# Five layer norms: two opening column groups side by side, the root's spread between their low parts, residuals in other banks

**Trace summary.** One profiled execution on the slowest core, in us unless ns is written; L12 is line 12 of the kernel. 1 busy time (PEld: TensorE's weight loads), 2 busy tenths in 40 slices (PEclk: granted clock), 3 DMA queues, 4 the chain that ended last, 5 costly groups with the idle time before them and its releaser, 6 DMA issues.

```text
span 3053.6 us, 37934 instructions
## 1 busy us (share of the span) xinstructions
PE 2968.5 (97%) x13918; PEld 2433.4 (80%) x13918; DVE 1486.8 (49%) x2645; ACT 649.6 (21%) x1436; POOL 2002.1 (66%) x2041
## 2 busy tenths in 40 slices
PE   8989999999999998999999999999999999999998
PEld 6867778788888877778888888778878888888886
DVE  6668784533323786877443322466431321324543
ACT  3256333200001326433220000000121211211000
POOL 6755454867777765545677777787776565555775
PEclk9999999999999999999999999999999999999999
DMA  4322212333323322222333323323223223222232
GB/s 145 97 75 63 69 63 63 131 92 99 97 91 113 110 90 70 66 63 63 107 97 96 96 94 95 98 90 101 96 91 107 76 83 98 82 83 78 95 97 75
DMA packets 86923, 274.39 MB, mean 90 GB/s; under 512 B 10368, under 2 KB 11008, under 8 KB 86784
## 3 DMA queue, kind: packets, MB, share of 16 engines
q1 hardware_dynamic: 85248, 270.44, 28.1%
q10 hardware_dynamic: 1536, 2.10, 0.3%
HBM read 266.21 MB, written 4.19 MB: 89 GB/s over the span
## 4 chain that ended last, share of the span: by engine, by line
PE 89%; DVE 7%; ACT 2%; issue 1%; POOL 1%; DMA 0%; DVEq 0%; SPq 0%; ACTq 0%; POOLq 0%
PE PS L493 59%; PE PS L542 13%; PE PS L772 5%; PE PS L780 3%; PE PS L843 2%; PE PS L820 1%; PE PS L831 1%; PE PS L1059 1%; PE PS L506 1%; ACT TB L1161 1%; DVE SMALLS L1676 0%; PE PS L1034 0%; PE PS L1046 0%; DVE SQ L1708 0%; PE PS L580 0%
## 5 line engine op out<-in xcount | busy, mean ns | idle before, releaser
L463 POOL TENSOR_TENSOR WL<-RAW,WH 128x512 fp32r<-128x512 f32 (+2 forms) x538 | 798.1, 1483 | 9.9
L455 POOL TENSOR_TENSOR POOL_C<-POOL_C 128x1 f32<-128x1 f32 x538 | 127.3, 237 | 982.8 <-PE PS L493 553.2
L493 PE MATMUL PS<-XNH,WH 128*128 128x512 f32 x1752 | 692.1, 395 | 3.2 <-DVE OQK L2242 1.6
L493 PE MATMUL PS<-XNL,WH 128*128 128x512 f32 x1752 | 682.6, 390 | 0.0
L460 POOL TENSOR_TENSOR WL<-RAW,WH 128x512 fp32r<-128x512 f32 x420 | 584.1, 1391 | 35.0
L456 POOL TENSOR_SCALAR WH<-RAW 128x1024 fp32r<-128x1024 f32 (+3 forms) x538 | 531.6, 988 | 0.6 <-issue 0.2
L493 PE MATMUL PS<-XNH,WL 128*128 128x512 f32 x1752 | 433.2, 389 | 0.1
L493 PEld LDWEIGHTS PS<-XNH,WH 128*128 128x128 f32 x1752 | 328.3, 187 | 75.9 <-issue 8.3
L493 PEld LDWEIGHTS PS<-XNL,WH 128*128 128x128 f32 x1752 | 328.4, 187 | 71.0 <-issue 3.1
L493 PEld LDWEIGHTS PS<-XNH,WL 128*128 128x128 f32 x1752 | 327.9, 187 | 70.1 <-POOL WL L463 1.2
L542 PE MATMUL PS<-WH,XNH 128*128 128x512 f32 x704 | 279.1, 396 | 7.0 <-ACT VEXT L1161 2.9
(11 more groups left out here) (374 smaller groups left out, 4535.0 us busy)
## 6 DMA issues: line engine op xcount, KB each, us to landing
RAW<-w_oslot SPq DMA_DIRECT2D x56, 512.0 KB, 3.5
RAW<-w_L0ffn SPq DMA_DIRECT2D x44, 512.0 KB, 3.5
RAW<-w_L1ffn SPq DMA_DIRECT2D x44, 512.0 KB, 3.5
RAW<-w_od SPq DMA_DIRECT2D x32, 512.0 KB, 3.5
RAW<-w_L0G SPq DMA_DIRECT2D x24, 512.0 KB, 3.6
RAW<-w_L1G SPq DMA_DIRECT2D x24, 512.0 KB, 3.5
RAW<-w_epg SPq DMA_DIRECT2D x16, 512.0 KB, 3.5
RAW<-w_eug SPq DMA_DIRECT2D x16, 512.0 KB, 3.5
```

The source lines that it names most:

```text
L455: nc.gpsimd.tensor_tensor(POOL_C[:, 1:2], POOL_C[:, 0:1], POOL_C[:, 0:1], ALU.add)
L463: nc.gpsimd.tensor_tensor(WL[:, half, at_:w], RAW[:, slot, at_:w], WH[:, half, at_:w].bitcast(F32), ALU.subtract).then_inc(S("weights_spli ...
L493: mm = nc.tensor.matmul(bank, w[:, slot, k * cols:(k + 1) * cols], x[:, k0 + k, :], start=first and j == 0 and w is WH and x is hi, stop=l ...
```

**Timings so far.**

| | before |
|---|---|
| device time, median of three | 3057.13 us (3056.61 to 3058.96) |
| the profiled execution: its time / its span | 3055.41 us / 3053.6 us |
| TensorE, matmul (PE) | 2968.5 us busy, 97% of the span, 13918 matmuls |
| GpSimd (POOL) | 2002.1 us, 66% |
| VectorE (DVE) | 1486.8 us, 49% |
| ScalarE (ACT) | 649.6 us, 21% |
| chain that ended last, by engine | PE 89%, DVE 7%, ACT 2%, issue 1%, POOL 1% |
| granted TensorE clock, mean | 0.995 of full speed |

**Reference program.**

```python
def _rms(x, g):
    xf = x.astype(jnp.float32)
    y = xf * lax.rsqrt(jnp.mean(xf * xf, axis=-1, keepdims=True) + EPS)
    return (y * g.astype(jnp.float32)).astype(x.dtype)

def _layer(x, li, ...):
    xn = _rms(x, norm_mix_g)
    z = jnp.einsum('btd,dc->btc', xn, w_in)
    ...
    x = x + jnp.einsum('btd,de->bte', merged, w_out)

    xn = _rms(x, norm_ffn_g)
    gu = jnp.einsum('btd,df->btf', xn, w_gate_up)
    g, u = jnp.split(gu, 2, axis=-1)
    return x + jnp.einsum('btf,fd->btd', jax.nn.silu(g) * u, w_down)

def even_layer(x, norm_g, w_in, pool_w, pool_scale, ws, bs, w_out):
    h = rmsnorm(x, norm_g)
    z = h @ w_in
    ...
    return x + jnp.concatenate([y_a, y_b], axis=-1) @ w_out
```

**Modification.** At the norms v = 1 to 5 a new function takes the place of the first column group, the sum, the second group and the spread. It runs the high passes of both groups for k = 0 to 6, then those for k = 7, then the sum over the tokens, then the low pass of the first group, the spread, and the low pass of the second. The residual of the output projection moves from banks 0 and 1 to 2 and 3, and that of the even layer from 3 and 7 to 3 and 5; the banks that are claimed behind it are claimed in two parts. On VectorE the low half of tile k is made ahead of the sum's k - 1. Its core:

```diff
@@ -495,19 +495,6 @@
-            def first_columns(v, bank, c, slot):
...
@@ -571,6 +558,31 @@
+            def opening_pair(v, banks, c, sums, roots):
+
+                def high(half, k):
+                    pe.wait_ge(S("xn_ready"), 8 * v + k + 1)
+                    for x in (XNH, XNL):
+                        nc.tensor.matmul(PS[banks[half]][:, :], WH[:, (c + half) % 2, k * P:(k + 1) * P],
+                                         x[:, k, :], start=k == 0 and x is XNH, stop=False)
+
+                for half in range(2):
+                    claim(banks[half])
+                    pe.wait_ge(S("high_ready"), c + half + 1)
+                    for k in range(KD - 1):
+                        high(half, k)
+                for half in range(2):
+                    high(half, KD - 1)
+                sum_tokens(v, sums)
+                for half in range(2):
+                    pe.wait_ge(S("weights_split"), c + half + 1)
+                    for k in range(KD):
+                        mm = nc.tensor.matmul(PS[banks[half]][:, :], WL[:, (c + half) % 2, k * P:(k + 1) * P],
+                                              XNH[:, k, :], start=False, stop=k == KD - 1)
+                    mm.then_inc(S("chunk_done"), 1)
+                    if half == 0:
+                        spread_roots(v, roots)
+
@@ -592,18 +604,21 @@
                 for j in range(8):
                     b = j % 4
                     c = seg("conv") + j
+                    if li and j < 2:
+                        if j == 0:
+                            opening_pair(2 * li, (0, 1), c, 6, 7)
+                        release[b] = L("conv_raw", j + 1)
+                        continue
                     claim(b)
-                    if li == 0 and j < 2:
+                    if j < 2:
                         if j == 0:
                             first_pair(0, (PS[0][:, :], PS[1][:, :]), c)
-                    elif j == 0:
-                        first_columns(2 * li, PS[b][:, :], c, c % 2)
                     else:
                         by_columns(PS[b][:, :], c, c % 2, KD, XNH, XNL)
                     release[b] = L("conv_raw", j + 1)
                     if j == 0:
                         sum_tokens(2 * li, 6)
-                    if j == (1 if li else 2):
+                    if j == 2 and not li:
                         spread_roots(2 * li, 7)
                 claim(4)
                 c = seg("small")
@@ -905,11 +920,9 @@
                         gate_high(18 + i, 0)
                         gate_high(18 + i, 1)
                         gate_low(18 + i)
-                residual(f"L{li}wout", 2 * li, (0, 1), [(KD, 0)], MH, ML, order=LATE_FIRST,
+                residual(f"L{li}wout", 2 * li, (2, 3), [(KD, 0)], MH, ML, order=LATE_FIRST,
                          ready=lambda k: L("merged_ready", k + 1))
 
-
-                claim(0, 1, 2, 3)
 
                 def up(i):
                     for t in range(2):
@@ -919,13 +932,11 @@
                         if not first:
                             pe.wait_ge(*L("hidden_used", i * 2 + t - 1))
                         if first and t == 0:
-                            first_columns(2 * li + 1, PS[0][:, :], c, s)
-                            sum_tokens(2 * li + 1, 4)
+                            opening_pair(2 * li + 1, (0, 1), c, 4, 5)
+                            claim(2, 3)
                         else:
                             by_columns(PS[2 * t][:, :], c, s, KD, XNH, XNL)
-                        by_columns(PS[2 * t + 1][:, :], c + 1, 1 - s, KD, XNH, XNL)
-                        if first and t == 0:
-                            spread_roots(2 * li + 1, 5)
+                            by_columns(PS[2 * t + 1][:, :], c + 1, 1 - s, KD, XNH, XNL)
 
                 looped(pe, KF // 2, up)
                 for b in range(4):
@@ -974,17 +985,14 @@
 
             for g in range(4):
                 c = FIRST[f"epa{g}"]
+                if g == 0:
+                    opening_pair(4, (0, 1), c, 6, 7)
                 for t in range(2):
-                    claim(t)
-                    if g == 0 and t == 0:
-                        first_columns(4, PS[0][:, :], c, c % 2)
-                        sum_tokens(4, 6)
-                    else:
+                    if g:
+                        claim(t)
                         by_columns(PS[t][:, :], c + t, (c + t) % 2, KD, XNH, XNL)
                     release[t] = (S("e_a"), 2 * g + t + 1)
-                if g == 0:
-                    spread_roots(4, 7)
-                else:
+                if g:
                     pool_mix(g - 1)
                 c = FIRST[f"epg{g}"]
                 for t in range(2):
@@ -1015,12 +1023,12 @@
                 by_columns(PS[b0 + 1][:, :], c, c % 2, KD, XNH, XNL)
                 by_columns(PS[b0 + 2][:, :], c + 1, (c + 1) % 2, KD, XNH, XNL)
                 release[b0] = release[b0 + 1] = release[b0 + 2] = (S("ey_ready"), 8 + j + 1)
-            residual("eout", 4, (3, 7), [(KD, 0), (KD, 8)], EYH, EYL, ready=lambda k: (S("ey_ready"), k + 1))
-
-
-
-
-            claim(0, 1, 2, 3, 4, 5, 6, 7)
+            residual("eout", 4, (3, 5), [(KD, 0), (KD, 8)], EYH, EYL, ready=lambda k: (S("ey_ready"), k + 1))
+
+
+
+
+            claim(0, 1, 2, 4)
 
             def scores(s, n):
 
@@ -1093,9 +1101,10 @@
             for s in range(N_SLOT):
                 for q in range(7):
                     c, b = FIRST[f"oslot{s}"] + q, 6 + (7 * s + q) % 2
-                    if s == 0 and q == 0:
-                        first_columns(5, PS[b][:, :], c, c % 2)
-                        sum_tokens(5, 4)
+                    if s == 0 and q < 2:
+                        if q == 0:
+                            opening_pair(5, (6, 7), c, 4, 5)
+                            claim(3, 4, 5)
                     else:
                         if q >= 2:
                             pe.wait_ge(S("oqk_ready"), 6 * s + q - 1)
@@ -1106,9 +1115,6 @@
                         if s % 4 == 1 and q < 2:
                             pe.wait_ge(S("ovn_ready"), 4 * (s // 4) + (1, 4)[q])
                         by_columns(PS[b][:, :], c, c % 2, KD, XNH, XNL)
-                    if s == 0 and q == 1:
-                        spread_roots(5, 5)
-                        claim(4, 5)
                     if s:
                         attend_after(s - 1, q)
                 if s % 4 == 0:
@@ -1629,10 +1635,10 @@
                         dve.wait_ge(S("x_updated"), 8 * update + k + 1)
                         V.tensor_scalar(XOUT[:, k, :], X[:, k, :], col2("final_g")[:, k:k + 1], 0.0, ALU.mult, ALU.add
                                         ).then_inc(S("xg_ready"), 1)
+                    if v < 6:
+                        low_part(v, k)
                     if k > 1:
                         add_square(v, k - 1)
-                    if v < 6:
-                        low_part(v, k)
                 add_square(v, KD - 1)
                 roots(v)
 
@@ -2087,7 +2093,7 @@
                     if i:
                         merged_low(15 + i)
                 merged_low(23)
-                add_residual(2 * li, (0, 1), seg("wout"), 1)
+                add_residual(2 * li, (2, 3), seg("wout"), 1)
 
                 def hidden(i):
                     for t in range(2):
@@ -2176,7 +2182,7 @@
                 dve.wait_ge(S("e_gb"), j + 1)
                 then(V.tensor_tensor(e, e, GA[:, j % 2, :], ALU.mult))
                 split(EYH[:, 8 + j, :], EYL[:, 8 + j, :], e, S("ey_ready"))
-            add_residual(4, (3, 7), FIRST["eout"], 2)
+            add_residual(4, (3, 5), FIRST["eout"], 2)
 
 
             def exchanged(of, sets):
```

**Outcome.** The edit hardly moved the run time (-0.43%).

| | before | after |
|---|---|---|
| device time, median of five | 3057.13 us (3056.6 to 3061.8) | 3045.25 us (3044.18 to 3045.59) |
| span of the profiled execution | 3053.6 us | 3042.4 us |
| TensorE busy | 2968.5 us | 2965.7 us |
| VectorE / GpSimd busy | 1486.8 / 2002.1 us | 1494.3 / 2000.8 us |

The ratio is 0.9957, with a 95% interval of 0.9942 to 0.9971. The kernel became 11.9 us faster, and the time lies 0.25 us under the range that was forecast.

A forecast was written before the change was run, and what follows sets the result against it. TensorE, busy 97% of the span, was taken as the bound. Idle waits of 8.4 us plus 1.5 us lost overlap made 9.9 us; giving back 1.6 us left 8.3 us: 3048.8 us, range 3045.5 to 3053.0 us.

The forecast's parts named there:

- What there was to win: TensorE's waits around the five layer norms: 8.4 us idle plus 1.5 us lost overlap over six waits, 9.9 us.
- other banks for the residual: At the first column groups: other banks remove the claim waits, listed as 1.7 us (two norms) and 1.1 us.
- the low half of tile 7: Wanted after 28 matmuls, 6.4 us; in the worst norm at 1933.2, and there at 1932.6; its waits were 4.0 us.
- the next high half would be written during the second low pass: Longer groups hold weight slots longer, but the next high half should be written in the second low pass; no loss priced.
- 1.6 us would be given back: Total loss set against the 9.9 us to win at the norms, leaving 8.3 us.
- late squares at the even norm: In the worst norm the last square would end near 1935, TensorE asking at 1934.1: 0.5 to 1 us given back.
- 0.3 us at a feed-forward norm: Squares coming later at the other feed-forward end: perhaps 0.3 us given back.
- 0.1 to 0.3 us at the odd layer's bank: Odd layer's third group: a low pass of 1.8 us covers most of a 1.9 us wait; 0.1 to 0.3 us stays.
- each wait costs only its idle time and its overlap: Per TensorE wait: idle time, 0.16 us lost overlap, and 0.1 us for a longer first matmul; 1.5 us over six waits.
- The strongest way to the slower side: Spread or next weights late at all five norms, some 2.5 us each, with late squares: 3062 us; slower given 0.05.

**Why the prediction was too small in size, though its main mechanism held.**

Main cause of the outcome: TensorE no longer idles at five layer norms. The changed kernel took 3045.25 us against 3057.13 us, and by the two traces 10.1 us of it were won at the norms. With the banks put back alone 3.55 us of those were lost; with the groups' high passes in turn instead of side by side 3.1 us; with the spread behind both low passes 2.0 us, 1.8 of them in the odd layer; with the order on VectorE put back alone, nothing. With the groups in turn and the old order on VectorE together, 7.2 us were lost, and 1.5 us more at the even norm, where the granted clock fell.

- What there was to win, 8.4 us of listed waits and 1.5 us of lost overlap, 9.9 us: right. Measured 1.12, 1.78, 1.14, 2.86 and 3.17 us, 10.07 in all. A wait that the profile lists at 0.8 us cost 1.1, and one of 1.6 us cost 1.84 when the spread was put back.
- That other banks for the residual remove the waits for a free bank, and that the low half of tile 7, the last of the input, now wanted 6.4 us after the product's start instead of 3.2 us, is there in time: right. It came 3.2 to 4.1 us after the start at the five norms, and no wait for it is left anywhere.
- That the next high half would be written during the second low pass: right, GpSimd wrote it from 1931.46 to 1932.51 us while that pass ran.
- That 1.6 us would be given back, 0.5 to 1 us by late squares at the even norm, 0.3 us at a feed-forward norm, 0.1 to 0.3 us at the odd layer's bank (1.6 us is the sum of the upper ends): this is the step that failed. It measured 0 us. The last square was put near 1935 us in the time of the kernel before, 8.2 us after the product's start. That is about what three VectorE instructions in a row give behind the tile's high half (there at 1929.99) at the 1.74 to 1.77 us that two of them had shown. The last square ended after 6.6 us at the even norm and 5.9 to 6.6 us at all five, and the sum is asked for after 7.25 us. The long durations are not a rate of VectorE but a wait for GpSimd's split of the weights. In the kernel before (GpSimd's split instructions are L460 and L463, the low half is L1591, and the sums of squares are L1598):

```profile
1928.78 1.60 POOL L460 TENSOR_TENSOR WL<-RAW,WH 128x512 fp32r<-128x512 f32 x1
...
1929.16 1.77 DVE L1598 TENSOR_TENSOR SQA<-SQA,SQ 128x512 f32<-128x512 f32 x1
...
1930.34 1.71 POOL L463 TENSOR_TENSOR WL<-RAW,WH 128x512 fp32r<-128x512 f32 x1
...
1930.85 1.74 DVE L1591 SCALAR_TENSOR_TENSOR XNL<-X,COL,XNH 128x512 fp32r<-128x512 f32 x1
1932.52 0.68 DVE L1598 TENSOR_TENSOR SQA<-SQA,SQ 128x512 f32<-128x512 f32 x1
```

  The square ended 0.55 us behind the first split instruction and the low half 0.54 us behind the second, and in the changed kernel the low half and the first square end 0.54 us behind one each, too. Two such instructions were left at that point, so the low half, which came late in the first of them, took 0.91 us and the last square, behind both, its short time. By the Trainium skill ("GPSIMD Engine Reference", Specifications) GpSimd shares its SBUF interfaces with VectorE, and VectorE instructions with two inputs in SBUF, the on-chip memory, contend with it. The trace agrees: with the square put ahead of the low half again, the same sum of squares took 1.78 us beside a split and 0.68 us behind the last.
- That each wait costs only its idle time and its overlap (a matmul is listed at 0.39 us and the next starts 0.23 us after it, so a wait also loses 0.16 us): incomplete, the second step that failed, at least in part. The sum had no term for the clock. Behind the 2.5 us wait at the even norm the granted clock fell to 1.2 GHz in two of four profiles of the kernel before, and 1.31 and 1.56 us more were lost there. The changed kernel has no wait at that norm, and none of the six profiles without that wait showed such a fall. On average over the four profiles that is 0.7 us that the sum lacked.
- The strongest way to the slower side, spread or weights late at all five norms: it didn't occur. TensorE passed the spread without a wait at each of the five. The diagonal was ready 1.2 us after the square root began at the even norm, inside a low pass of 1.8 us, and 0.57 us before the spread at each norm.

The forecast was 3.55 us too long. With nothing given back it would have been 3047.2 us, inside the stated range, so that step is the largest known part of the miss and not the whole of it; 0.2 us is that the waits were worth 10.07 us and not 9.9. The other 1.8 us lie outside what the traces show at the norms. Some 0.7 us of them is the clock behind the even norm. The last 1.1 us isn't settled: profiles of one kernel differed by up to 5 us outside the norms (the changed kernel by 3.6 us between two), and the interval allows a gain of 9 to 18 us (0.9971 to 0.9942). One comparison hints that more of it goes with the wait of 2.5 us. By their medians, the changed kernel, its second measurement and the four variants without that wait gained 1.0 to 3.2 us more than their norms did, while the one variant that kept the wait (groups in turn and the old order on VectorE) gained 0.2 us more, its own loss of clock left out. The medians, of five to ten executions each, are too loose to size it.

**What to carry to other kernels.**

Price a wait on a saturated TensorE by the start-to-start gap of the matmuls around it, not by the idle time alone, and look at the granted clock behind a long one: at 2.5 us it was low in three of five profiles. At a boundary where the last tile of the input comes late, running two groups side by side up to that tile doubles the time before it is needed; a free bank for the early start pays in full only together with it (0.35 us instead of 1.1 us at a feed-forward norm with the groups in turn and the old order on VectorE). Making the last tile's low half ahead of a square was worth 4.1 us with the groups in turn and nothing with them side by side. Such parts have to be judged together. Before pricing work that moves on VectorE by its old duration, count the GpSimd instructions that are left where it lands.

**What the runs showed of the hardware that was not expected.**

- A single wait of 2.5 us inside otherwise dense matmuls was followed by a stretch at 1.2 GHz in three of five profiles with that wait, at a cost of 1.3 to 1.6 us; matmuls then started 0.43 us apart instead of 0.23. The waits of 0.2 to 1.6 us at the norms were never followed by one, in any of eleven profiles.
- The same program on the same input varied by 13.5 us between executions on one chip (the kernel before, 3051.36 to 3064.86 us over 23 executions). Between profiles the differences lie in which of the stages with short, scattered matmuls the granted clock falls (near 184, 208, 1140 and 1468 us in the first profile of before), in single waits of TensorE for VectorE (near 350 and 1310 us 0.3 and 0.2 us in before, 1.4 us each in the second profile of the changed kernel), and at the opening (8 matmuls between 14 and 17 us in before, 14 in after), while the norms repeat to 0.2 us wherever the clock is the same.
- VectorE's instructions with two operands in SBUF took turns with GpSimd's split. In the trace of the kernel before, 74 of the 97 low halves and sums of squares (all norms) started while a GpSimd instruction ran, and 65 of these ended 0.53 to 0.55 us behind its end; the other nine, eight of them at the odd layer, ended 0.61 to 0.86 us behind it. The 23 that started outside took 0.68 to 0.74 us. With the square ahead of the low half again, the sum of squares took 1.78 us when it started within a split instruction and 0.68 us behind the last. A multiplication with one operand in PSUM took 0.69 us right beside a split, as here in the changed kernel:

```profile
1920.44 1.29 POOL L463 TENSOR_TENSOR WL<-RAW,WH 128x512 fp32r<-128x512 f32 x1
...
1921.19 0.69 DVE L1625 TENSOR_TENSOR HT<-PS,RT 128x512 f32<-128x512 f32 x1 [10.52 <-PE PS L493]
```

  GpSimd's own instruction grew from 1.29 us to 1.61 and 1.74 us where VectorE's fell together with it.
